# The late ring of expert rows begins in the keys' and values' place, the residual sums stand together, and VectorE adds one head in eight

### Which function is being tuned?

```python
x = x + mixed @ w_o[l]                                  # residual sums
x = x + peer_ffn(rms_norm(x, ffn_norm[l]), ...)

def block(xt):                                          # xt: tokens x 1024
    q = (xt @ w_q).reshape(TOKEN_BLOCK, PEER_HEADS, 2, PEER_HALF_DIM)
    sc = jnp.einsum('thcd,chnd->thcn', q, sub_keys, preferred_element_type=jnp.float32)
    top_s, top_i = lax.top_k(sc, k)                     # k = 16
    ...
    g = jax.nn.softmax(best_s, axis=-1)
    pre = jnp.einsum('td,thkd->thk', xt, u[idx], preferred_element_type=jnp.float32)
    coef = (g * jax.nn.gelu(pre, approximate=False)).astype(v.dtype)
    return jnp.einsum('thk,thkd->td', coef, v[idx])
```

### What was edited?

- The order of the late ring's buffers is turned around: it begins in the keys' and values' place, goes on with the early buffers, and takes the layers' place last. Its first gather waits for the last scores and values of the attention; the gather that first uses the layers' place waits for what the whole ring waited for.
- Two chunks of `u` of tile 2 are moved ahead of the first chunk of `v` (`AHEAD = 2`).
- The four residual sums of a group's second tile are done without routing slices between them; the slices come after the norm. For the last group ScalarE's exponentials and GELUs of tiles 0 and 1 and VectorE's weights from them move from behind the layers into the last tile's preparation.
- Head 3 of each tile (`VECTOR_HEAD = 3`) has its `v` rows multiplied and added by VectorE into the residual; ScalarE makes no diagonals and TensorE no matmuls for it. `v_used` then counts TensorE's rows alone.

```diff
+AHEAD = 2
+VECTOR_HEAD = 3
...
-        gathered = early + [cut(late_at + n * D, D) for n in range((layer_end - late_at) // D)]
-        gathered += [cut(keys_at + n * D, D) for n in range((2 * (first_at - keys_at)) // D)]
+
+
+        gathered = [cut(keys_at + n * D, D) for n in range((2 * (first_at - keys_at)) // D)]
+        FIRST_EARLY = len(gathered)
+        gathered += early
+        FIRST_LAYER = len(gathered)
+        gathered += [cut(late_at + n * D, D) for n in range((layer_end - late_at) // D)]
         NB = len(gathered)
...
-        SEQ = [("u", k) for k in range(EARLY_CHUNKS)]
-        LATE_U = CHUNKS - EARLY_CHUNKS
+        SEQ = [("u", k) for k in range(EARLY_CHUNKS + AHEAD)]
+        LATE_U = CHUNKS - EARLY_CHUNKS - AHEAD
         v_next = 0
...
-                SEQ.append(("u", EARLY_CHUNKS + m))
+                SEQ.append(("u", EARLY_CHUNKS + AHEAD + m))
...
+        def on_vector(k):
+            return k % H == VECTOR_HEAD
+
+        v_at = {k: TOPK * sum(on_vector(m) == on_vector(k) for m in range(k)) for k in range(CHUNKS)}
+
         def buf(n):
-
-            return n % EARLY_BUFS if n < LATE else (n - LATE + EARLY_BUFS) % NB
+            return FIRST_EARLY + n % EARLY_BUFS if n < LATE else (n - LATE) % NB
...
+                    gp.wait_ge(s2_done[0], NA * G)
+                    gp.wait_ge(s2_done[1], NA * G)
+                    gp.wait_ge(pv2_done, NA * G)
+                if n == LATE + FIRST_LAYER:
+
                     gp.wait_ge(wo_done, 4 * NT)
                     gp.wait_ge(x2_added, 4 * NT)
                     gp.wait_ge(prep_evac, NP * NT)
                 if had[n] is not None:
                     was, wk_, wj = gather_of(had[n])
-                    gp.wait_ge(u_used if was == "u" else v_used, TOPK * wk_ + wj + 1)
+                    if was == "u":
+                        gp.wait_ge(u_used, TOPK * wk_ + wj + 1)
+                    else:
+                        gp.wait_ge(vector_used if on_vector(wk_) else v_used, v_at[wk_] + wj + 1)
...
+                    if n == 2 and g + 1 == G:
+                        for k in range(TG * H):
+                            exp_soft(k)
+                        for t in range(TG):
+                            gelu(H * t, H * t + H)
                     evac_prep(i, n)
...
-                for s in range(c * TOPK, (c + 1) * TOPK):
-                    n = H * TOPK * t + s
+                for j in range(TOPK):
+                    n, s = v_at[k] + j, c * TOPK + j
                     if n >= 4:
                         act.wait_ge(v_used, n - 3)
                     nc.scalar.activation(diag[:, n % 4, :], ident[:], ACT.Copy, scale=coef[:, t, s:s + 1])\
                         .then_inc(diag_done, 1)
...
-                    diagonals(m)
+                    if not on_vector(m):
+                        diagonals(m)
...
+            def rows_of_tile(t):
+                return x2r[:, t, :] if t < TG else x1[:, t % TG, :]
+
+            def added(k):
+
+                t, c = divmod(k, H)
+                if t < TG:
+                    dve.wait_ge(x2_back, 16 * TG)
+                for j in range(TOPK):
+                    n = place["v", k] + j
+                    s = c * TOPK + j
+                    dve.wait_ge(landed[buf(n)], count_of[n])
+                    if v_at[k] + j:
+                        dve.wait_ge(vector_used, v_at[k] + j)
+                    nc.vector.scalar_tensor_tensor(rows_of_tile(t), gathered[buf(n)][:], coef[:, t, s:s + 1],
+                                                   rows_of_tile(t), ALU.mult, ALU.add).then_inc(vector_used, 1)
+
             def finish(t):
                 dve.wait_ge(acc_done, t + 1)
+                dve.wait_ge(vector_used, TOPK * (t + 1))
...
+                early_over[0] = True
                 yield from tops_of(*range(2 * H, 2 * H + 6))
                 while not dense_over[0]:
                     yield
-                for k in range(2 * H):
-                    weigh(k)
...
+                    if on_vector(k):
+                        assert k < k_w
+                        added(k)
+                    if k % H == 1 and k > 1:
 
                         finish(finished_tiles)
...
                 i = TG * g + TG - 1
                 mean_squares(i)
                 for n in range(4):
-                    side(5)
                     combine(i, n)
                 prep_norm(i)
-                side(6)
+                routed[i] = H
                 if g + 1 < G:
                     first_norm(g + 1)
-                    side(24)
-                routed[i] = H
+                    side(40)
+                else:
+                    while not early_over[0]:
+                        side(1)
+                    side(14)
+                    for k in range(TG * H):
+                        weigh(k)
...
-                    m = H * TOPK * t + s
+                    m = v_at[k] + j
...
-                weighted(k)
+                if not on_vector(k):
+                    weighted(k)
```

More of the change, by code:

```diff
@@ L222, in build @@
         landed = [sem(f"gathered{i}") for i in range(NB)]
-        u_used = sem("u_used"); v_used = sem("v_used"); gelu_done = sem("gelu_done")
+        u_used = sem("u_used"); v_used = sem("v_used"); vector_used = sem("vector_used"); gelu_done = sem("gelu_done")
         coef_done = sem("coef_done"); diag_done = sem("diag_done"); acc_done = sem("acc_done")
@@ L862, in second_attention, with exp_soft, gelu @@
                         first_norm(g + 1)
-                    evac_prep(i, n)
+                    if n == 2 and g + 1 == G:
[3 more added lines that the diff above has]
+                            gelu(H * t, H * t + H)
+                    evac_prep(i, n)
+            def exp_soft(k):
+                t, c = divmod(k, H)
+                cols = slice(c * TOPK, (c + 1) * TOPK)
+                act.wait_ge(soft_in, k + 1)
+                nc.scalar.activation(soft[:, t, cols], soft[:, t, cols], ACT.Exp,
+                                     accum_out=pstat[:, 0, k:k + 1]).then_inc(soft_exp, 1)
+            def gelu(k0, k1):
+                t = k0 // H
+                act.wait_ge(u_used, k1 * TOPK)
+                cols = slice((k0 % H) * TOPK, (k0 % H + k1 - k0) * TOPK)
+                nc.scalar.activation(coef[:, t, cols], coef[:, t, cols], ACT.Gelu).then_inc(gelu_done, k1 - k0)
             load_x(0)
@@ L875, in _ @@
                 second_attention(g)
-            def exp_soft(k):
-                t, c = divmod(k, H)
-                cols = slice(c * TOPK, (c + 1) * TOPK)
-                act.wait_ge(soft_in, k + 1)
-                nc.scalar.activation(soft[:, t, cols], soft[:, t, cols], ACT.Exp,
-                                     accum_out=pstat[:, 0, k:k + 1]).then_inc(soft_exp, 1)
-            def gelu(k0, k1):
-                t = k0 // H
-                act.wait_ge(u_used, k1 * TOPK)
-                cols = slice((k0 % H) * TOPK, (k0 % H + k1 - k0) * TOPK)
-                nc.scalar.activation(coef[:, t, cols], coef[:, t, cols], ACT.Gelu).then_inc(gelu_done, k1 - k0)
             def diagonals(k):
@@ L899, in diagonals @@
                         .then_inc(diag_done, 1)
[L901 to L904, removed]
             k = TG * H
@@ L945, in _ @@
             dense_over = [False]
+            early_over = [False]
             topped = [0]
@@ L1022, in weigh @@
                                                soft[:, t, cols], ALU.mult, ALU.mult).then_inc(coef_done, 1)
+            def rows_of_tile(t):
+                return x2r[:, t, :] if t < TG else x1[:, t % TG, :]
+            def added(k):
+                t, c = divmod(k, H)
+                if t < TG:
[8 more added lines that the diff above has]
+                                                   rows_of_tile(t), ALU.mult, ALU.add).then_inc(vector_used, 1)
             def finish(t):
                 dve.wait_ge(acc_done, t + 1)
+                dve.wait_ge(vector_used, TOPK * (t + 1))
                 if t:
                     dve.wait_ge(out_sent, 16 * t)
-                if t < TG:
-                    dve.wait_ge(x2_back, 16 * TG)
-                rows_of = x2r[:, t, :] if t < TG else x1[:, t % TG, :]
+                rows_of = rows_of_tile(t)
                 nc.vector.tensor_tensor(ostage[:], rows_of, psum[:, 4 + 2 * (t % 2):6 + 2 * (t % 2), :]
@@ L1050, in experts @@
                     yield
-                for k in range(2 * H):
-                    weigh(k)
                 finished_tiles = 0
                 k_w = 2 * H
-                for m, (kind, k) in enumerate(SEQ):
-                    if m < EARLY_CHUNKS:
-                        continue
+                for kind, k in SEQ[EARLY_CHUNKS:]:
                     if kind == "u":
@@ L1065, in experts @@
                                 k_w += 1
-                    elif k % H == 1 and k > 1:
+                        continue
+                    if on_vector(k):
+                        assert k < k_w
+                        added(k)
```

(1 more changed line is left out.)

### What did one profiled run look like?

One profiled execution on the slowest core, in us unless ns is written; L12 is line 12 of the kernel. 1 busy time (PEld: TensorE's weight loads), 2 busy tenths in 40 slices (PEclk: granted clock), 3 DMA queues, 4 the chain that ended last, 5 costly groups with the idle time before them and its releaser, 6 DMA issues.

```text
span 2528.6 us, 21446 instructions
## 1 busy us (share of the span) xinstructions
PE 2126.8 (84%) x7292; PEld 1269.4 (50%) x7292; DVE 1168.4 (46%) x2970; ACT 530.6 (21%) x1314; POOL 1139.0 (45%) x1070
## 2 busy tenths in 40 slices
PE   7999999856989988778867888888878788898887
PEld 6677566646856755465745333333333333333333
DVE  0111234386788837799682544443336322233330
ACT  1111034212111101243211122222122122222221
POOL 1000000002335725566303766777776667677762
PEclk9999996977988889857879899989988888999889
DMA  5222252357666978977826999999999999999994
GB/s 150 99 100 72 114 185 84 142 200 263 252 225 226 346 267 309 378 247 252 298 100 242 343 352 355 346 349 366 358 366 352 364 350 360 367 361 362 353 347 184
DMA packets 209051, 681.92 MB, mean 270 GB/s; under 512 B 20144, under 2 KB 20144, under 8 KB 208944
## 3 DMA queue, kind: packets, MB, share of 16 engines
q0 software_dynamic: 148032, 537.87, 57.4%
q1 hardware_dynamic: 57968, 135.80, 14.9%
q10 hardware_dynamic: 2944, 6.89, 0.8%
HBM read 677.33 MB, written 3.15 MB: 269 GB/s over the span
## 4 chain that ended last, share of the span: by engine, by line
PE 65%; DVE 13%; issue 10%; DMA 5%; POOL 2%; ACT 2%; another core or an unknown queue 1%; ACTq 0%; SPq 0%; DVEq 0%; PEldq 0%
PE ps L1461 64%; DVE sb_arena L1010 4%; DMA sb_arena<-in_peer_u,sb_idx 3%; POOL sb_arena L540 2%; DMA sb_wring<-in_w_out 1%; DMA sb_gains<-in_norm_g 1%; DVE sb_arena L1405 1%; DMA sb_wring<-in_w_in 1%; DVE sb_arena L987 0%; DVE sb_arena L992 0%; DVE sb_arena L996 0%; PE ps L1770 0%; DVE sb_arena L956 0%; DVE sb_arena L971 0%
## 5 line engine op out<-in xcount | busy, mean ns | idle before, releaser
L1461 PE MATMUL ps<-sb_arena 128*128 128x512 f32 (+6 forms) x3040 | 1191.5, 547 | 245.9 <-issue 199.9
L540 POOL DMA_INDIRECT sb_arena<-in_peer_u,sb_idx x512 | 623.3, 1217 | 1045.9 <-DVE sb_idx L1000 498.6
L1461 PEld LDWEIGHTS ps<-sb_arena 128*128 128x128 f32 (+3 forms) x3040 | 565.1, 200 | 844.7 <-issue 786.7
L1010 DVE CUSTOM_DVE_ANT_0 sb_arena<-sb_arena 128x1024 f32<-128x1024 f32 x512 | 616.4, 1224 | 672.7 <-DMA sb_arena<-in_peer_u,sb_idx 580.0
L540 POOL DMA_INDIRECT sb_arena<-in_peer_v,sb_idx x512 | 503.4, 983 | 301.0 <-issue 137.5
L1461 PE MATMUL ps<-sb_arena,sb_wring 128*128 128x256 f32 (+2 forms) x2816 | 545.5, 357 | 26.3 <-issue 18.7
L1461 PEld LDWEIGHTS ps<-sb_arena,sb_wring 128*128 128x128 f32 x2816 | 476.8, 204 | 83.2 <-issue 24.4
L898 ACT ACTIVATE sb_arena<-sb_ident,sb_coef 128x128 f32<-128x128 f32 x512 | 198.8, 399 | 906.1 <-PE ps L1461 433.0
L1461 PE MATMUL ps<-sb_wring,sb_arena 128*128 128x512 f32 (+3 forms) x608 | 260.0, 585 | 34.2 <-DMA sb_wring<-in_w_out 12.1
L1461 PEld LDWEIGHTS ps<-sb_wring,sb_arena 128*128 128x128 f32 (+1 forms) x608 | 118.5, 199 | 166.0 <-issue 122.6
L1203 DVE TENSOR_REDUCE sb_stat<-ps 128x1 f32<-128x144 f32 (+3 forms) x32 | 16.2, 507 | 94.0 <-PE ps L1461 93.9
(11 more groups left out here) (219 smaller groups left out, 1074.8 us busy)
## 6 DMA issues: line engine op xcount, KB each, us to landing
sb_wring<-in_w_in SPq DMA_DIRECT2D x52, 1024.0 KB
sb_wring<-in_peer_w_q SPq DMA_DIRECT2D x32, 1024.0 KB
sb_wring<-in_w_o SPq DMA_DIRECT2D x16, 1024.0 KB
sb_wring<-in_w_out SPq DMA_DIRECT2D x8, 1024.0 KB
sb_arena<-in_peer_u,sb_idx POOLq DMA_INDIRECT x512
sb_arena<-in_peer_v,sb_idx POOLq DMA_INDIRECT x512
sb_arena<-in_x ACTq DMA_DIRECT2D x8, 512.0 KB, 7.1
sb_wring<-in_w_up_pool SPq DMA_DIRECT2D x4, 1024.0 KB
```

Source lines behind the costliest of these rows:

```text
L540: nc.gpsimd.indirect_dma_start(gathered[buf(n)][:], None, table, bass.IndirectOffsetOnAxis(ap=idx[:, t, s:s + 1], axis=0))\
L1010: nc.vector.tensor_tensor_reduce(out=gathered[buf(n)][:], in0=gathered[buf(n)][:], in1=xn[:, t % TG, :], scale=1.0, scalar=0.0, op0=ALU.mu ...
L1461: return nc.tensor.matmul(o, l, r, start=start, stop=stop)
```

### How fast was the old version?

| quantity | value |
|---|---|
| median of 3 runs | 2525.59 us (2518.39 to 2551.01) |
| profiled execution: time | 2530.39 us |
| profiled execution: span | 2528.6 us |
| TensorE busy over the span | 2126.8 us (84%) |
| VectorE busy | 1168.4 us (46%) |
| ScalarE busy | 530.6 us (21%) |
| GpSimd busy | 1139.0 us (45%) |
| gather queue: bytes, share of the 16 DMA engines | 537.87 MB, 57.4% |

### What happened to the run time?

Run time stayed within half a per cent, up by 0.49%.

The changed kernel takes 2542.16 us (median of 42 runs, 2526.18 to 2554.32), beside 2527.39 us for the kernel before (42 runs). The ratio is 1.0049, with a 95% interval of 1.0037 to 1.0061: half a per cent slower. (The ratio compares the runs as a whole; the quotient of the two medians is 1.0058.) The profiled execution after has a span of 2540.3 us, against 2528.6 us.

What follows compares the result with a forecast made beforehand. From the end of the layers onward the kernel was taken as bound by fetching expert rows. The terms 24 + 12 + 20 = 56 us, on a median of 2525.6, gave 2470 us, range 2432 to 2508.

Steps and rivals of the forecast that it cites:

- The first term: At the late ring's start: 16 gathers need only the end of the scores and move into the idle gap, 24 us.
- The second term: Before the last preparation: the four residual sums, standing together, end about 12 us sooner, an estimate.
- The third term: In the late gathers: TensorE loses 64 of 512 rows, 161 us of work, mostly hidden; 20 us counted.
- The strongest way to the other side: In the late ring: VectorE holds buffers, 752 gathers cost 0.1 us more each, 75 us in all, about 2565 us.

### Why was the prediction wrong?

The forecast was 2470 us, 2.2% faster than 2525.6; the kernel became 0.5% slower. That the stage is bound by fetching rows held for most of it: the end follows the last gather by 38 us before (last gather issued at 2486.45, TensorE's last matmul over at 2524.1) and by 39 us after (2496.61 and 2535.8), and the last gather came 10 us later.

**Main cause.** The two chunks of `u` that the change puts ahead of the first `v` chunk. With these alone taken back, the changed kernel took 2491.72 us, a ratio of 0.9833 to the kernel before (0.9785 to 0.9881), where the whole change had 1.0049: they cost some 2.2%, more than the 1.7% (some 42 of the forecast 56 us) that all the rest of the change gained.

**The first term, 24 us from 16 gathers moved into the idle gap, was counted without asking which gathers they are and who lets their buffers go.** That is the step that failed. They are rows of `u` of tile 2. Their indices come from a routing that VectorE ends at 1299 us, so the gather engine waited 39.5 us for it, where the `v` rows of tile 0 could have been issued from 1271. Their buffers come free with VectorE's dots, and those stand in VectorE's order behind the routing of seven heads and the weights of 16 chunks, until 1368. So the ring filled with 23 rows nobody could take, the gather engine stopped again for 13.9 us, and TensorE began its `v` rows at 1394 instead of 1366. Of a lead that could have been 27 gathers at 1400 us (56 instead of 29, without the chunks ahead) 11 were left. With one `v` chunk put ahead of the two chunks of `u`, the kernel took 2517.67 us (ratio 0.9960), and with the first dots put ahead of five of the seven routings 2519.85 us (0.9980, 0.9958 to 1.0002): the first turns the loss into a gain, the second cancels it.

The gap was also not empty. The 16 gathers, issued from 1299.8 on, fell into TensorE's preparation, which took 51.4 us instead of 34.8; VectorE's weights of the 16 chunks, in the same stretch, took 15.8 us. In all four kernels in which they fell there the preparation took 51.4 to 52.0 us. In the four others (the two with the old start of the ring, and the two in which a `v` chunk goes first and the 16 gathers are issued before the preparation begins) it took 34.1 to 34.9, and with a `v` chunk first the weights took 5.6 us. The forecast put this collision at nothing. By what way the gathers hold up both engines no run shows, nor how much of the 2.2% is due to it.

**The remaining lead was given back in the tail.** Between 1400 and 2400 us the changed kernel issued 665 gathers, the kernel before 682. At 1.48 us each, 17 gathers are 25 us, and the lead of 11 was 16 us; the difference, 9 us, is about the 10 us by which the last gather came later. Part of it seems to go with the order that the chunks ahead leave behind: with head 3 back on TensorE there were still only 671, without the two chunks 679. But with the first dots put ahead of the routing, in the same order of gathers, there were 675, so the order is not all of it; each count is from one profile. All five kernels with two chunks of `u` ahead issued 128 to 130 gathers between 1800 and 2000 us, the three kernels without them 135 to 138. There the order with two chunks ahead has three `v` chunks in a row, and TensorE in the changed kernel is busy for 49.70 of the 50 us from 1950 while the DMA share is 0.88, as the windows over all engines show (PE, PEld, DVE, ACT, POOL busy, then PEclk, DMA share, GB/s):

```profile
1950.00:2000.00 50.00, 49.70 (x116) 21.77 (x115) 19.30 (x31) 12.70 (x31) 30.87 (x29) 1.00 0.88 308
```

The same order ends with three `v` chunks in a row. The changed kernel's last matmuls on TensorE's timeline, without a pause to the end, and its last gather, which waited for TensorE:

```profile
2472.32 63.49 PE L1505 MATMUL ps<-sb_arena 128*128 128x512 f32 x144 [3.95 <-issue]
```

```profile
2496.61 0.94 POOL L560 DMA_INDIRECT sb_arena<-in_peer_v,sb_idx  x1 [0.78 <-PE ps L1505]
```

So there TensorE's pace, 1.72 us from one gather to the next, set the end, and not the fetching. In the five kernels with the chunks ahead this last unbroken stretch is 58 to 66 us long, in the three others 28 to 32.

That these runs of three are what costs the gathers is argued from the windows and timelines, not shown by a run of its own, and the kernel without the chunks ahead has a DMA share of 0.88 from 1950 to 2000 us too; how the 1.3% divides that lies between one `v` chunk in front (0.9960) and no chunk of `u` ahead (0.9833) is open. A kernel without chunks ahead and with all heads on TensorE was not tried.

**The second term, 12 us from the residual sums standing together, held in its size, but that the preparation also ended 12.1 us earlier is chance.** From the first sum's start to the last's it was 21.2 us and is 10.2 (1277.13 to 1287.35), 11 us less. The first sum itself came 17.8 us sooner, which the forecast had not counted, and the preparation then took 16.6 us longer, which it had not counted either; what is left of the three is the 12.1 us (1346.1 instead of 1358.2). And the end of the preparation only lets buffers go, and what filled them then waited on VectorE; the routing slices that used to stand between the sums, while VectorE waited for TensorE anyway, now stand ahead of the dots.

**The third term, 20 us from taking 64 rows off TensorE, was nothing that can be measured.** In the kernel before, that part alone gave 1.0004 (0.9981 to 1.0027). With the 64 additions done and their results not used, and TensorE still doing head 3, the changed kernel had 1.0054 against 1.0049, so the relief alone is worth some 1 us, within the intervals. TensorE's busy time from 1400 to 2450 us fell by 95 us and its idle time rose by 90 us, so its work was not what the ring waited for on the whole. The additions take a little back: 6 gathers fewer between 1400 and 2400 us in both pairs of kernels (682 to 676 and 671 to 665). The 161 us of TensorE's work were also read too high: they take 629 ns for each matmul, but in the same row 1873 matmuls, which overlap, keep TensorE busy for 875.0 us, 467 ns each, and 64 rows are then 120 us.

**The strongest way to the other side** named in the forecast was VectorE holding ring buffers, by alternating dots and additions, for 2565 us. VectorE did hold the ring, but through the routing ahead of its dots at the start, not through the additions: giving head 3 back to TensorE changed the ratio from 1.0049 to 1.0028 only.

### What carries over to other kernels?

Work that is moved into an idle gap has to have its inputs there (here the indices) and a consumer that is free to take it; a ring that is filled with rows whose consumer is late stops for everything behind them, so what goes first should be what can both start first and leave first. A gap is idle only for some engines: here the work moved into it went with a preparation that took 16.6 us longer. When a small routine is pulled out of another's waiting time to let a critical step go sooner, look at where it lands in its engine's order: here it moved from waiting time to the front of the dots that the ring depended on. Work taken off an engine is worth something only if its idle time does not grow by the same amount.

### What did the runs show of the hardware?

A gather is issued more slowly beside VectorE's operations on whole rows, and by how much depends on the operation. Three stretches of the changed kernel's timeline of POOL, first beside an idle VectorE, then beside dots, then beside additions:

```profile
2247.25 0.94 POOL L560 DMA_INDIRECT sb_arena<-in_peer_v,sb_idx  x1 [0.30 <-issue]
2248.49 0.93 POOL L560 DMA_INDIRECT sb_arena<-in_peer_v,sb_idx  x1 [0.30 <-issue]
...
2259.97 1.89 POOL L560 DMA_INDIRECT sb_arena<-in_peer_u,sb_idx  x1 [0.30 <-issue]
2262.16 1.66 POOL L560 DMA_INDIRECT sb_arena<-in_peer_u,sb_idx  x1 [0.31 <-issue]
2264.13 1.93 POOL L560 DMA_INDIRECT sb_arena<-in_peer_u,sb_idx  x1 [0.30 <-issue]
```

```profile
1494.24 1.08 POOL L560 DMA_INDIRECT sb_arena<-in_peer_v,sb_idx  x1 [0.30 <-issue]
1495.63 1.08 POOL L560 DMA_INDIRECT sb_arena<-in_peer_v,sb_idx  x1 [0.30 <-issue]
```

The same place in the kernel that has head 3 back on TensorE and does no additions:

```profile
1494.21 0.94 POOL L560 DMA_INDIRECT sb_arena<-in_peer_v,sb_idx  x1 [0.30 <-issue]
1495.46 0.94 POOL L560 DMA_INDIRECT sb_arena<-in_peer_v,sb_idx  x1 [0.30 <-issue]
```

The changed kernel's dots and additions of these stretches, in VectorE's timeline:

```profile
2259.82 1.23 DVE L1033 CUSTOM_DVE_ANT_0 sb_arena<-sb_arena 128x1024 f32<-128x1024 f32 x1 [44.37 <-DMA sb_arena<-in_peer_u,sb_idx]
...
2261.79 1.23 DVE L1033 CUSTOM_DVE_ANT_0 sb_arena<-sb_arena 128x1024 f32<-128x1024 f32 x1 [0.73 <-DMA sb_arena<-in_peer_u,sb_idx]
```

```profile
1490.45 19.34 DVE L1061 SCALAR_TENSOR_TENSOR sb_arena<-sb_arena,sb_coef 128x1024 f32<-128x1024 f32 x14 [22.31 <-DMA sb_arena<-in_peer_v,sb_idx]
```

From start to start a gather takes 1.24 us beside an idle VectorE and 1.97 to 2.19 us beside these dots; between 1371 and 1379 us, beside dots without a pause, it is 2.29 us. Beside the 14 additions that stand without a pause from 1490.45 on it is 1.39 us, and without additions, at the same place, 1.24 to 1.25 us. The Trainium skill, SBUF — State Buffer, section "Who interferes with whom", says that a VectorE instruction with two inputs in SBUF contends with a GpSimd instruction that reads SBUF. The trace agrees as far as it goes: dot and addition have two SBUF inputs of 1024 elements, the gather reads its indices there, and both slow it; why the dots cost a gather 1.05 us and the additions 0.15 us no run here shows. The Trainium skill, Perfetto Trace Analysis, section "GPSIMD Engine Instruction", advises timing GpSimd by the spacing of starts and not by the reported durations; here both tell the same.

This fits how little the additions cost. At 0.15 us for each of 64 additions the issue is stretched by some 10 us, an estimate from the two spacings, and 64 additions more beside the gathers moved the ratio by 0.0026, some 7 us (1.0028 to 1.0054, intervals overlapping). The 25 to 35 us that had been expected of them went by gathers of 1.6 to 2.0 us, which is what the rows show beside dots, not beside additions.
